# Two heads on 128 partitions in the attention of a decoder step, conv taps moved ahead, and a narrower last conv block

### What is the reference?

```python
z = rmsnorm(h, g_mix) @ w_in
q, k, v, og, lr, cv = jnp.split(z, SPLITS, axis=-1)
log_a = jax.nn.log_sigmoid(lr @ w_forget_up + b_forget) / 16
# per token and head: S_t = diag(a_t) S_{t-1} + k_t v_t^T, o_t = q_t S_t
o, s_new = gla_chunked(q * DK ** -0.5, k, v, log_a, s0)
o = rmsnorm(o, g_gla_out) * silu(og)
a, gate = jnp.split(cv, 2, axis=-1)
u = a * sigmoid(gate)
c, buf_new = causal_depthwise_conv(u, buf0, w_conv, b_conv)    # 31 taps, 512 channels
c = silu(layernorm(c, g_conv_ln, b_conv_ln))
h = h + concat([o, c]) @ w_out
# then a mixture of experts, a per-layer embedding and a final norm: not touched
```

### What was edited?

The heads are taken in pairs: two heads of 64 channels fill 128 partitions. A pair has one transpose for q and one for k; its state `St` lies on 128 partitions, `Smid` is block-diagonal (128 x 256, its other blocks zero) so that one product serves both heads, and one matmul 256 wide makes both updates, of which VectorE reads the diagonal blocks. Scores stay one matmul for each head, on 64 of the 128 rows, the two heads of a pair in different PSUM banks. The scaled states are made by ScalarE, at the head of each tile. The decay matmul gives three sums instead of two, so that both scalings start from `St`. 48 instead of 36 conv taps come ahead of the attention, with the first tile's log gate and decay among them. The last of the three conv blocks is 320 instead of 384 wide, and part of the layer norm covers 1088 instead of 1152 columns. The sample states are loaded and stored by two DMAs each instead of one.

```diff
+WIDE = [min(BLK, REAL - BLK * b) for b in range(NBLK)]      # 384, 384, 320
...
-            def state_scaled(n, j):                          # on GpSimd
-                pl.tensor_tensor(Smid[:], St[:], EL[j][:, :, 0:1].to_broadcast([DK, H, DV]), ALU.mult).then_inc(Sm_rdy, 1)
-                pl.tensor_tensor(Slast[:], Smid[:], EL[j][:, :, 1:2].to_broadcast([DK, H, DV]), ALU.mult).then_inc(Sm_rdy, 1)
+            def state_scaled(n, j):                          # on ScalarE, first in gla(n, j)
+                act.wait_ge(E_rdy, n + 1)
+                if late(n, 1):
+                    act.wait_ge(S_rdy, n)
+                for hd, p, rows_of, cols in HEADS:
+                    x = act.activation(Smid[rows_of, p, cols], St[rows_of, p, :], ACT.Copy, scale=EL[j][rows_of, p, 0:1])
+                x.then_inc(Sm_rdy, 1)
+                for p in range(HP):
+                    x = act.activation(Slast[:, p, :], St[:, p, :], ACT.Copy, scale=EL[j][:, p, 2:3])
+                x.then_inc(Sm_rdy, 1)
...
-            REST = 13                                        # VectorE
-            BESIDE = (K + REST) // 4
+            REST = 7
+            BESIDE = [10, 10, 9, 9]
...
             for i in range(2 * (K - REST)):
                 taps(i // (K - REST), i % (K - REST), 1, i)
-                if i % STEP == STEP - 1:
-                    n = NBLK + i // STEP
+                n = NBLK + i // STEP
+                if i % STEP == STEP - 1 and n < NBLK * CC:
                     block_done(n // NBLK, n % NBLK)
+                if i == 2 * (K - REST) - 5:
+                    log_gate(0)
+                if i == 2 * (K - REST) - 3:
+                    decay_qk(0)
...
-                for hd in range(H):
-                    x = dve.scalar_tensor_tensor(St[:, hd, :], bk["qT"][0:DK, hd * DV:(hd + 1) * DV], EL[j][:, hd, 1:2],
-                                                 Slast[:, hd, :], ALU.mult, ALU.add)
+                for hd, p, rows_of, cols in HEADS:
+                    x = dve.scalar_tensor_tensor(St[rows_of, p, :], bk["qT"][rows_of, hd * DV:(hd + 1) * DV],
+                                                 EL[j][rows_of, p, 1:2], Slast[rows_of, p, :], ALU.mult, ALU.add)
...
-                        x = pe.matmul(psum[:, 2 * b + part, 0:BLK], wcv[c % 2][w][:, k, col:col + P],
-                                      xnT[m][:, k, b * BLK:(b + 1) * BLK], start=k + w + m == 0,
+                        x = pe.matmul(psum[:, 2 * b + part, 0:WIDE[b]], wcv[c % 2][w][:, k, col:col + P],
+                                      xnT[m][:, k, b * BLK:b * BLK + WIDE[b]], start=k + w + m == 0,
...
-                pe.matmul(bk["qT"][0:DK, 0:P], qk[:, 0:DK], ident, start=True, stop=True)
-                for hd in range(1, H):
-                    pe.transpose(bk["qT"][0:DK, hd * P:(hd + 1) * P], qk[:, hd * DK:(hd + 1) * DK], ident)
-                for hd in range(H):
-                    x = pe.transpose(bk["kT"][0:DK, hd * P:(hd + 1) * P], qk[:, QW + hd * DK:QW + (hd + 1) * DK], ident)
+                pe.matmul(bk["qT"][:, 0:P], qk[:, 0:P], ident, start=True, stop=True)
+                pe.transpose(bk["qT"][:, P:2 * P], qk[:, P:2 * P], ident)
+                for p in range(HP):
+                    x = pe.transpose(bk["kT"][:, p * P:(p + 1) * P], qk[:, QW + p * P:QW + (p + 1) * P], ident)
...
-                    x = pe.matmul(bk["sc"][:, hd * P:(hd + 1) * P], qkT[:, H + hd, :], qkT[:, hd, :], start=True, stop=True)
+                    x = pe.matmul(SC[:, hd % 2, p, :], qkT[rows_of, HP + p, :], qkT[rows_of, p, :],
+                                  start=True, stop=True)
...
-                for hd in range(H):
-                    out = bk["o"][:, hd * DV:(hd + 1) * DV]
-                    pe.matmul(out, qkT[:, hd, :], Smid[:, hd, :], start=True, stop=False)
-                    x = pe.matmul(out, PT[:, hd, :], v_sb[j][:, hd * DV:(hd + 1) * DV], start=False, stop=True)
+                for p in range(HP):
+                    pe.matmul(bk["o"][:, 2 * DV * p:2 * DV * (p + 1)], qkT[:, p, :], Smid[:, p, :], start=True, stop=False)
+                    for hd in range(2 * p, 2 * p + 2):
+                        x = pe.matmul(bk["o"][:, hd * DV:(hd + 1) * DV], PT[:, hd, :], v_sb[j][:, hd * DV:(hd + 1) * DV],
+                                      start=False, stop=hd % 2 == 1)
...
-                for hd in range(H):
-                    x = pe.matmul(bk["qT"][0:DK, hd * DV:(hd + 1) * DV], qk[:, QW + hd * DK:QW + (hd + 1) * DK],
-                                  v_sb[j][:, hd * DV:(hd + 1) * DV], start=True, stop=True)
+                for p in range(HP):
+                    pair = slice(2 * DV * p, 2 * DV * (p + 1))
+                    x = pe.matmul(bk["qT"][:, pair], qk[:, QW + p * P:QW + (p + 1) * P], v_sb[j][:, pair], start=True, stop=True)
...
-            sp.dma_start(o["gla_sample"], s0).then_inc(out_st, 16)
+            for m, side_rows in SIDES:
+                sp.dma_start(o["gla_sample"].rearrange("k b (p m) v -> k b p m v", m=2)[:, :, :, m, :], s0[side_rows]
+                             ).then_inc(out_st, 16)
```

More of the change, by code:

```diff
@@ L23 @@
 H, DK, DV = 4, 64, 128
+HP = H // 2
 QW, VW = H * DK, H * DV
@@ L32 @@
 NBLK = TOK // BLK
+REAL = SEQ + NS
+WIDE = [min(BLK, REAL - BLK * b) for b in range(NBLK)]
 G, E, FF = 4, 8, 256
@@ L49 @@
 CONSTS = [("ident", P), ("tric", P), ("tris", P), ("cmask", P), ("cmasks", P), ("upper", P), ("ones", P),
-          ("halves", 2), ("seqsum", NB), ("seqone", NB), ("desc8", E), ("desc4", G), ("eidx", NE),
+          ("halves", 3), ("seqsum", NB), ("seqone", NB), ("desc8", E), ("desc4", G), ("eidx", NE),
           ("steps", E), ("tidx", EXTRA), ("count", P), ("token", 2 * NT),
@@ L75, in constants @@
     put("ones", 1.0)
-    put("halves", np.concatenate([s < MID, s >= MID], 1) / TAU)
+    put("halves", np.concatenate([s < MID, s >= MID, s >= 0], 1) / TAU)
     b = np.arange(NB)[None, :]
@@ L199, in bass_decoder_step @@
         gog = at(R3 + NT * VW, NT, VW)
-        s0 = at(R2 + 4096, NB, H * DV)[0:DK].rearrange("p b (h d) -> p b h d", d=DV)
-        qm = at(R2, H, NB, NS)[0:DK]
+        s0 = at(R2 + 4096, NB, HP * DV).rearrange("p b (h d) -> p b h d", d=DV)
+        qm = at(R2, HP, NB, NS)
         km = at(R2 + 2048, NB, QW)
@@ L286, in bass_decoder_step @@
         E2 = sb("E2", QW)
-        EL = [sb(f"EL{j}", H, 2, parts=DK) for j in range(2)]
-        ELs = sb("ELs", H, NB, parts=DK)
+        EL = [sb(f"EL{j}", HP, 3) for j in range(2)]
+        ELs = sb("ELs", HP, NB)
         v_sb = [sb(f"v{j}", VW) for j in range(2)]
@@ L291, in bass_decoder_step @@
         qk = sb("qk", 2 * QW)
-        qkT = sb("qkT", 2 * H, P, parts=DK)
+        qkT = sb("qkT", 2 * HP, P)
         PT = sb("PT", H, P)
-        St = sb("St", H, DV, parts=DK)
-        Smid = sb("Smid", H, DV, parts=DK)
-        Slast = sb("Slast", H, DV, parts=DK)
+        St = sb("St", HP, DV)
+        Smid = sb("Smid", HP, 2 * DV)
+        Slast = sb("Slast", HP, DV)
         eps = sb("eps", 1)
@@ L469, in bass_decoder_step @@
         bk = {n: psum[:, b, :] for n, b in ZB.items()}
+        HEADS = [(hd, hd // 2, slice(DK * (hd % 2), DK * (hd % 2 + 1)), slice(DV * (hd % 2), DV * (hd % 2 + 1)))
+                 for hd in range(H)]
+        SIDES = [(m, slice(DK * m, DK * (m + 1))) for m in range(2)]
+        SC = psum[:, ZB["kT"]:ZB["sc"] + 1:2, HP * P:2 * HP * P].rearrange("s m (p t) -> s m p t", t=P)
         def rows(t, n):
@@ L541, in _ @@
                 if k == 4:
-                    sp.dma_start(s0, a["state_gla"]).then_inc(s0_in, 16)
+                    for m, side_rows in SIDES:
+                        sp.dma_start(s0[side_rows], a["state_gla"].rearrange("k b (p m) v -> k b p m v", m=2)[:, :, :, m, :]
+                                     ).then_inc(s0_in, 16)
                 sp.dma_start(wo_raw[k % 4], a["w_out"][:, k]).then_inc(wo_in[k // 2 % 2], 16)
@@ L546, in _ @@
             sp.wait_ge(S_rdy, NT - 1)
-            sp.dma_start(o["gla_prompt"], St[:]).then_inc(out_st, 16)
+            for m, side_rows in SIDES:
+                sp.dma_start(o["gla_prompt"].rearrange("k (p m) v -> k p m v", m=2)[:, :, m, :], St[side_rows]
+                             ).then_inc(out_st, 16)
             def mix_io(n, j):
@@ L673, in _ @@
             sp.wait_ge(fin_out[1], 16 * 4)
-            sp.wait_ge(out_st, 32)
+            sp.wait_ge(out_st, 64)
         @block.gpsimd
@@ L682, in _ @@
             pl.memset(ids[:, NTILE:NTILE + AHEAD], NOWHERE)
+            pl.memset(Smid[:], 0.0)
             pl.memset(St[:], 0.0).then_inc(zero, 1)
@@ L718, in sample_tap, with gla @@
                     pl.tensor_tensor(accs, sprod, over_samples(cvec[:, 0, :].unsqueeze(2)), ALU.add).then_inc(sconv, 1)
-            def gla(n, j):
-                state_scaled(n, j)
-                pl.wait_ge(Sm_rdy, 2 * n + 2)
+            def gla(n):
+                if late(n, 1):
+                    pl.wait_ge(S_rdy, n)
                 for q in range(5):
```

(111 more changed lines are left out.)

17 lines of the change are left out of this document (6 added, 11 removed).

### What does the profiler show before the change?

The page is one execution under the profiler, slowest core; times in us unless marked ns, Lnnn a source line. Parts: engine busy times, 40 slices in busy tenths (PEclk is TensorE's granted clock), DMA queues, the critical chain, the costliest instruction groups (busy, mean ns, idle before and its releaser), DMA issues.

```text
span 1084.7 us, 14622 instructions
## 1 busy us (share of the span) xinstructions
PE 1001.1 (92%) x4992; PEld 546.2 (50%) x4992; DVE 727.0 (67%) x865; ACT 479.4 (44%) x735; POOL 244.6 (23%) x241
## 2 busy tenths in 40 slices
PE   4999999999999988999618999999999999999996
PEld 2666555555554556555404545455444545445443
DVE  6689547787777586444487767777776767466873
ACT  5532132222222632332234655665565546465764
POOL 3000046676610531111010222112212213200000
PEclk9999999999999869999758999999999999999998
DMA  8254400000000604222666999999999989631421
GB/s 291 81 168 119 20 2 1 1 0 0 0 1 31 218 9 121 79 77 78 239 232 247 373 383 373 340 358 372 378 362 365 337 293 354 225 141 68 153 100 58
DMA packets 52811, 191.14 MB, mean 176 GB/s; under 512 B 19665, under 2 KB 21090, under 8 KB 37922
## 3 DMA queue, kind: packets, MB, share of 16 engines
q1 hardware_dynamic: 41826, 172.76, 45.1%
q0 software_dynamic: 10944, 17.85, 4.5%
HBM read 181.50 MB, written 31.09 MB: 196 GB/s over the span
## 4 chain that ended last, share of the span: by engine, by line
PE 78%; DMA 9%; DVE 6%; issue 3%; ACT 3%; POOL 1%; SPq 0%; DVEq 0%; POOLq 0%; ACTq 0%
PE psum L1776 14%; PE psum L2007 12%; PE psum L1736 9%; PE psum L2083 9%; PE psum L1921 9%; PE psum L2025 8%; DMA arena<-xn,ids 7%; PE psum L1994 3%; PE psum L2073 3%; PE psum L1963 1%; PE psum L1843 1%; PE psum L1842 1%; PE psum L1846 1%; DMA arena<-in_x 1%; PE psum L1954 1%
## 5 line engine op out<-in xcount | busy, mean ns | idle before, releaser
L2007 PE MATMUL psum<-arena 128*128 128x512 f16 x888 | 201.7, 384 | 4.4 <-DVE arena L1558 4.4
L1554 DVE TENSOR_TENSOR arena<-arena 128x1024 f16<-128x1024 f32 x148 | 174.2, 1216 | 2.6 <-ACT arena L1059 2.6
L1245 DVE SCALAR_TENSOR_TENSOR arena<-arena,wc (+1 forms) x120 | 166.4, 1386 | 12.2 <-DVE arena L1245 11.3
L1776 PE MATMUL psum<-arena 128*128 128x512 f16 (+1 forms) x864 | 152.2, 330 | 0.9 <-issue 0.9
L1059 ACT ACTIVATE arena<-arena 128x1024 f16<-128x1024 f32 x148 | 147.1, 1048 | 0.0
L2007 PEld LDWEIGHTS psum<-arena 128*128 128x128 f16 x888 | 87.7, 99 | 104.5 <-DVE arena L1558 5.0
L2025 PE MATMUL psum<-arena 128*128 128x512 f32 x296 | 133.2, 593 | 1.2 <-DVE arena L1592 1.2
L1776 PEld LDWEIGHTS psum<-arena 128*128 (+1 forms) x864 | 68.0, 98 | 78.1 <-issue 9.3
L1921 PE MATMUL psum<-arena 128*128 128x512 f16 x432 | 97.8, 384 | 0.8 <-DVE arena L1409 0.8
L1736 PE MATMUL psum<-arena 128*128 128x384 f16 x576 | 96.5, 330 | 0.8 <-DVE arena L1211 0.8
L2083 PE MATMUL psum<-arena 128*128 128x512 f16 x432 | 94.7, 379 | 0.0
(11 more groups left out here) (278 smaller groups left out, 1252.7 us busy)
## 6 DMA issues: line engine op xcount, KB each, us to landing
arena<-in_w_gu SPq DMA_DIRECT2D x74, 1024.0 KB, 8.6
arena<-in_w_dn SPq DMA_DIRECT2D x37, 1024.0 KB, 7.0
arena<-yrows SPq DMA_DIRECT2D x18, 512.0 KB, 4.8
side<-in_w_tok SPq DMA_DIRECT2D x16, 388.0 KB, 3.9
arena<-in_x SPq DMA_DIRECT2D x9, 512.0 KB, 4.9
side<-in_x SPq DMA_DIRECT2D x9, 512.0 KB, 4.0
xn<-arena SPq DMA_DIRECT2D x9, 512.0 KB, 2.9
out_y<-arena SPq DMA_DIRECT2D x9, 512.0 KB, 3.0
```

The costliest lines, as they stand in the source:

```text
L1245: dve.scalar_tensor_tensor(acc, src, w[:, k:k + 1], acc, ALU.mult, ALU.add).then_inc(conv, 1)
L1554: dve.tensor_tensor(wsp[s][1][:, part], wgu[s][:, part], wsp[s][0][:, part], ALU.subtract).then_inc(ws_lo, 1)
L1776: x = pe.matmul(out, xnT[w][:, k, bass.ds(n * P, P)], wtok[m][:, k, col:col + width], start=k + w + m == 0, stop=k == KC - 1 and w == 1)
L2007: x = pe.matmul(psum[:, 2 + s, :], xgT[s][w][:, k, :], wsp[s][m][:, k, :], start=k + w + m == 0, stop=k == KC - 1 and w == 1)
```

### What were the times without the change?

| what | value |
|---|---|
| time, median of 3 runs | 1086.09 us (1085.01 to 1086.21) |
| the profiled execution: its own time, its span | 1086.95 us, 1084.7 us |
| TensorE matmuls, busy | 1001.1 us (92%) |
| VectorE, ScalarE, GpSimd, busy | 727.0, 479.4, 244.6 us |
| chain that ended last, by engine | TensorE 78%, DMA 9%, VectorE 6%, issue 3% |
| mean granted clock of TensorE | 0.954 |
| conv projections in the chain | about 24 to 125 us |
| attention tiles in the chain | about 125 to 349 us |

### What did the forecast say?

TensorE was taken to bound the eight attention tiles, with VectorE becoming the limit in the conv block. 1086.1 less 20 for attention and 3.5 for the conv block gave 1062.6, say 1063 us, range 1056 to 1072.

### What happened to the run time?

The edit saved 3.2% of the run time.

The changed kernel takes 1050.78 us (median of 4 runs, 1047.3 to 1052.18) against 1085.9 us (median of 4 runs too, one more than above): a ratio of 0.9675 (95% interval 0.9653 to 0.9696), 35 us less. Its profiled execution took 1051.49 us with a span of 1049.7 us.

What follows compares the result with a forecast made beforehand.

Steps and rivals of the forecast that it cites:

- the sum for the attention: Attention tiles: savings on products, updates, turning, decay sums and scores together 2.5 us a tile, 20 us over eight tiles.
- the turning of q and k: Attention tile: transposes of q and k go from eight to four, estimated to save 0.6 us a tile.
- the decay sums: Attention tile: decay sums go from eight small matmuls to four, saving 0.3 us a tile.
- the scores: Attention tile: scores on two halves of the rows save about 0.2 us a tile.
- The 0.9 on the products with the state: Attention tile: mid-state products, half as many and twice as wide, go from 1.9 to 1.0 us, saving 0.9.
- The 0.5 on the updates: Attention tile: state updates go from 1.5 to 1.0 us a tile, saving 0.5.
- TensorE bounds the attention tiles, VectorE and ScalarE do not: From 146 to 349 us TensorE is always busy, so work removed there shortens the end; VectorE and ScalarE should not limit.
- The opposing way: Attention: ScalarE's scaling and 48 taps ahead delay decays and scores about 3 us a tile, giving 1090 us; slower 0.03.
- The conv block, 3.5 us: Conv block: 192 matmuls lose a sixth, 5.3 us, but VectorE becomes the limit, so 3.5 us is counted.
- the forecast's own rows: Profile rows cited for the conv block: VectorE busy 27.61 of 28 us, waiting 0.40 and 2.09 us before its last blocks.
- The taps ahead cost nothing: Before attention: the twelve taps moved ahead fall into the 11 us and more VectorE waited for the first log gate.
- merely moving along: After 349 us: w_out loads, layer norm and the projection only move along, with no saving counted.

### Why the direction was right and the size too small

The forecast was 1063 us, 23 us less, of which 20 from attention tiles that TensorE bounds and 3.5 from the conv block. It came out at 1050.78 us, 35 less, below the stated range.

**The main cause.** In the old kernel each head's product with the mid state used 64 rows of TensorE and was followed by a score product (the masked scores times v) on 128 rows: eight changes of rows a tile. At each change TensorE lost about 0.2 us (0.42 us for a product of two passes, where it takes 0.22 without the change), and in every second tile its granted clock then fell to half for some 3.4 us. Pairing the heads makes both products use 128 rows, and both losses end. This is shown from both sides, by the time and by the attention stretch, which runs from the end of the first tile's decay sums to the first load of w_out. The old kernel with nothing but these products sorted by kind took 1068.62 us, 16 us less than the old kernel beside it (1084.57), and its stretch 194.7 us for 210.4. The changed kernel with the 64-row products put back in turn took 1064.48 us, 14 us more than the changed kernel, and its stretch 192.4 us for 179.0. With the same alternation on 128 rows it took 1051.01 us, so neither order nor count is the cause. By the Trainium skill, page TensorEngine Tiling (Array Packing), section Key Properties, changing the tiling mode drains TensorE; the trace agrees in that each change cost about 0.2 us, a price that the page does not give.

**The step that failed** is the sum for the attention, 2.5 us a tile: it put two terms at nothing. One is the score products, which the change leaves as they are, and which took 0.89 us a tile for 1.67, because their 64-row neighbours are gone. The other is the granted clock, 0.97 over 210 us in the rows of the kernel before and 1.00 after, worth about 6 us. The forecast priced only the instructions that the change removes, widens or moves to other rows, each at its mean time in the trace. Taken from the chains at full clock, a tile saves about 3.1 us: 0.70 on the products with the state (forecast 0.9), 0.78 on the score products (forecast nothing), 0.15 on the updates (forecast 0.5), 0.70 on the turning of q and k (0.6), 0.22 on the decay sums (0.3), 0.44 on the scores (0.2), and 0.11 on the projection behind the updates (nothing; no run took this one apart). Over eight tiles that is 25 us; with the 6 of the clock it makes the 31.3 us by which the stretch shrank, where the forecast had 20. About 18 of the 31 come from the changes of rows: 1.48 us a tile on the two kinds of products, 12 in all, and the clock.

Two terms came near or missed for another reason than the size of the work. The 0.9 on the products with the state was near by luck: it was put down to half as many instructions, but with as many as before, 128 wide on all rows, they take 0.99 us a tile, and paired 0.97. The 0.5 on the updates held part of the clock unseen, for 1.5 us a tile was the mean of 1.02 at full clock and 1.90 with the clock at half.

**TensorE bounds the attention tiles, VectorE and ScalarE do not:** right. TensorE is busy 178.60 of 178.60 us after the change. The opposing way, that ScalarE's scaling and the taps ahead delay each tile by 3 us, did not come: in the tile at 187 us ScalarE scales for 1.62 and 0.69 us, and stood idle for 5.35 us shortly before.

**The conv block, 3.5 us:** too much. That VectorE becomes the limit was right, and TensorE did finish 5.2 us sooner (119.45 us for 124.69). But it then waited 3.97 us, until VectorE had read its last block out, and the granted clock in the 8.1 us behind that wait was 0.69. The first tile's decay sums, with which the attention stretch begins, came at 137.99 us, where they had come at 137.95. VectorE's last block had come only 2.1 us forward, and the slower clock took that back; by the forecast's own rows VectorE had no more than 0.40 and 2.09 us of waits to lose there. This is one execution. In four others with the narrower block TensorE waited 2.93 to 4.50 us, the clock in the same 8.1 us was 0.80 to 0.87, and the decay sums came at 135.63 to 136.40 us. With the block 384 wide again they came at 136.84 us, and the kernel took 1052.07 us, not told apart from 1050.78. So the narrower block gave about 1 us at most.

**The taps ahead cost nothing:** right, but they gave nothing either: with 36 taps ahead as before the kernel took 1049.9 us.

**What stays open:** 35.1 us were gained, 31.3 of them in the attention stretch. The remainder lies behind it, in code that the forecast counted as merely moving along. From the first w_out load to the end the kernels with the same expert work spread from 731.9 to 736.4 us, the changed kernel at the low end, the old one at 735.4, and the changed kernel with the taps as before at 736.4. Single profiles spread by as much as this remainder, and no run gives it a cause. Open too is why the clock fell in every second tile of the old kernel and in only one tile of eight in the changed kernel with the alternation back: the stalled products come before each fall, but they do not by themselves settle whether it comes.

### What carries over to other kernels?

When matmuls on 64 and on 128 rows take turns, sort them by rows first: the order alone was worth 16 us of 1085 here, nearly half of what the whole rewrite gave. Price a matmul by its pass time in the chain (a pass is one instruction; a 128-wide float32 product has two), beside a pass of the same width elsewhere: 0.21 us for one that takes 0.11 in other company is a stall, and a change that removes its neighbours can remove it too. A granted clock under 1.00 in a stretch that is fully busy is time to be had, some 6 us here, and a TensorE that finishes sooner only to wait can lose the gain again to the clock.

### What did the runs show of the hardware?

- A change of rows shows in the weight loads too. In the changed kernel with 128-wide products on all rows, each load began 0.11 us before its matmuls, under the product before (155.75 and 155.86 us for one of the score products). With the 64-row products in turn, load and matmuls began together (202.78 and 202.78 us for one of the score products).
- TensorE's clock fell to half with an instruction always under way, at the end of 3.3 us of stalled passes. The dips were regular in the old kernel (0.97 over the stretch), rarer in the changed kernel with the alternation back (0.97 from 200 to 250 us, 1.00 before and behind it), and absent in the stretch of each kernel without it.
- A product 256 columns wide took 0.43 us for two passes, one 128 wide 0.22 without a change of rows; so pairing by itself saves nothing on these products: the changed kernel with 128-wide products on all rows ran at 1051.01 us. The gain is in the rows.
- The scores, still on 64 rows, now on alternate halves and into two PSUM banks, went from 1.09 to 0.65 us a tile. The Trainium skill, page TensorE: Matmul & The Clock Gate, section Why this matters for your kernels, says that small products on distinct row groups run at the same time; the shorter time fits, but no run here took the halves or the banks apart.
